# Selected attention inside the projection units of a two-layer streaming encoder

## The edit

All of selected attention moves into the projection units, in banks 4 to 7. Each unit takes a function that runs in its midst: on TensorE after the fourth of eight row blocks, on ScalarE and VectorE after their split of the next unit's weights. The selection rounds start in unit 3 rather than 7, with prompts and samples apart; softmax stands in units 7 and 8, the transposed weights in 9, the values in 10. After unit 11 and the transposes to `TM`, the stick-breaking logits of the prompts follow at once, head by head as banks 7, 5, 6, 4 come free. GpSimd's decays start after unit 7 and the sample logits, and its products come ahead of the load of the value cache. Some tiles get other places in SBUF.

```diff
@@ TensorE
-                def column_tiles(bank, hi, lo, ats, stride, nth):
+                def column_tiles(bank, hi, lo, ats, stride, nth, midway=None):
                     for f in range(KD):
+                        if f == KD // 2 and midway is not None:
+                            midway()
...
+                w_in_unit(0)
+                w_in_unit(1, gate_products)
+                w_in_unit(2, turn_kvi)
+                w_in_unit(3, index_prompts)
+                w_in_unit(4, turn_dsa_keys)
+                w_in_unit(5, index_samples)
+                sum_index_samples()
+                w_in_unit(6, dsa_prompts)
+                w_in_unit(7)
+                dsa_samples()
+                w_in_unit(8)
+                w_in_unit(9, turn_dsa_weights)
+                w_in_unit(10, dsa_values)
+                dsa_sample_values()
+                w_in_unit(11)
...
+                for h in range(HA):
+                    if h > 0:
+                        pe.wait_ge(mix_lo.sem, mix_lo.at(l, h))
+                    scores_prompt(h, SB_BANK[h], QA, lambda c: U[:, KA + c, :], z_mm)
                 pe.wait_ge(tm_act.sem, tm_act.at(l, TT))
                 pe.wait_ge(tm_dve.sem, tm_dve.at(l, TT))
-                pe.wait_ge(off_ready.sem, off_ready.at(l, 1))
-                scores_samples(qc_bd, ...).then_inc(z_mm.sem, 1)
-                attend_tail(0, dsa_w, dsa_sw, dsa_wT, dsa_swT, ...)
-                pe.wait_ge(mix_lo.sem, mix_lo.at(l, 3))
                 keys_T(1)
...
@@ ScalarE
+                w_in_unit(0, lambda: ada_pair(N_GAP1[l]))
+                w_in_unit(1, softplus)
+                w_in_unit(2, copy_kvi)
+                w_in_unit(3, relu_prompts)
+                w_in_unit(4, lambda: keys_T(0))
+                w_in_unit(5, relu_samples)
+                w_in_unit(6)
+                w_in_unit(7)
+                w_in_unit(8, exponentials)
+                w_in_unit(9, decays_and_dsa_weights)
+                w_in_unit(10, dsa_new_weights)
+                w_in_unit(11)
+                copy_tm(0)
+                copy_tm(1)
+                mix_prompts(0, 6, DSA_PV_BANK, 0)
+                mix_prompts(0, 6, DSA_PV_BANK, 1)
+                copy_tm(2)
+                mix_samples(0, 6)
+                act.wait_ge(tm_tr.sem, tm_tr.at(l, 2 * TT))
...
@@ VectorE
+                w_in_unit(0)
+                add_gap1()
+                w_in_unit(1, split_gate)
+                w_in_unit(2, sum_decays)
+                spread_queries()
+                w_in_unit(3, sum_index)
+                prompt_rounds(0)
+                w_in_unit(4, lambda: prompt_rounds(1, 2, 3))
+                prompt_rounds(4)
+                w_in_unit(5, select_own_weights)
+                read_sample_scores()
+                prompt_rounds(7)
+                w_in_unit(6, lambda: sample_rounds(0, 1, 2, 3))
+                sample_rounds(4)
                 dve.tensor_scalar(off[:], left[:], TAKEN_BELOW, LOGIT_OFF, ...).then_inc(off_ready.sem, 1)
+                w_in_unit(7, prompt_logits)
+                w_in_unit(8, prompt_weights)
+                sample_weights()
+                w_in_unit(9, copy_dsa_weights)
+                w_in_unit(10, spread_sb_queries)
+                w_in_unit(11)
+                copy_tm(0)
+                copy_tm(1)
+                mix_low_prompts(0, 6, DSA_PV_BANK, 0)
+                mix_low_prompts(0, 6, DSA_PV_BANK, 1)
+                copy_tm(2)
+                mix_low_samples(0, 6)
...
@@ GpSimd
                 pool.wait_ge(cum_ready.sem, cum_ready.at(l, 1))
-                pool.wait_ge(tm_act.sem, tm_act.at(l, 3))
-                pool.wait_ge(tm_dve.sem, tm_dve.at(l, 3))
                 pool.wait_ge(z_mm.sem, z_mm.at(l, 5))
+                pool.wait_ge(u_even.sem, u_even.at(l, 8))
+                pool.wait_ge(u_odd.sem, u_odd.at(l, 8))
...
```

More of the change, by code:

```diff
@@ new lines, in exponentials @@
+                def exponentials():
+                    act.wait_ge(neg_max_ready.sem, neg_max_ready.at(l, 1))
+                    for h in range(HA):
+                        for t, cols in enumerate((slice(0, P), slice(P, N))):
+                            ins = act.activation(dsa_w[:, h, cols], dsa_w[:, h, cols], ACT.Exp, scale=QSCALE,
+                                                 bias=small[:, 8 + 4 * t + h:9 + 4 * t + h],
+                                                 accum_out=small[:, 24 + 4 * t + h:25 + 4 * t + h])
+                    ins.then_inc(exp_ready.sem, 1)
+                    act.wait_ge(neg_max_ready.sem, neg_max_ready.at(l, 2))
+                    for i in range(PAIRS):
+                        ins = act.activation(dsa_sw[:, i, :], sample_logits(i), ACT.Exp, scale=QSCALE,
+                                             bias=small[:, 16 + i:17 + i], accum_out=small[:, 32 + i:33 + i])
+                    ins.then_inc(exp_ready.sem, 1)
@@ new lines, in decays_and_dsa_weights @@
+                def decays_and_dsa_weights():
+                    act.wait_ge(decay_ready.sem, decay_ready.at(l, 1))
+                    act.activation(q_in, k_in[:], ACT.Exp, scale=1.0 / GATE_TAU)
+                    act.activation(k_in[:], k_in[:], ACT.Exp, scale=-1.0 / GATE_TAU)
+                    act.activation(k_out, k_out, ACT.Exp, scale=1.0 / GATE_TAU)
+                    act.activation(decay[:], cumdecay[:], ACT.Exp, scale=1.0 / GATE_TAU).then_inc(decay_exp.sem, 1)
+                    for h in range(2):
+                        act.wait_ge(dsa_tr.sem, dsa_tr.at(l, h + 1))
+                        act.activation(dsa_wT[:, h, :], ps[:, 4 + h, 0:N], ACT.Copy)
+                    act.activation(dsa_swT[:, 0:2, :], ps[:, 4:6, N:N + P], ACT.Copy).then_inc(dsa_act_copied.sem, 1)
@@ L964, in attend_tail, with new_weights @@
+                def new_weights(ready):
+                    bank = (7, 3)[ready is wt_ready]
                     for i in range(PAIRS):
                         rows = slice(32 * i, 32 * i + 32)
[L966 to L970, removed]
+                        ins = act.activation(snT[rows, i, :], ps[rows, bank, 0:P], ACT.Copy)
+                    ins.then_inc(ready.sem, 1)
@@ L987, in _ @@
[L987 to L1006, removed]
@@ L1007, in _, with copy_tm @@
-                for n in range(7, NU // 2):
-                    w_in_unit(n)
-                for t in range(TT):
+                def copy_tm(t):
                     act.wait_ge(tm_tr.sem, tm_tr.at(l, 2 * t + 1))
                     act.activation(TM[:, t, 0:512], ps[:, 2 * t % 4, :], ACT.Copy).then_inc(tm_act.sem, 1)
[L1013 to L1027, removed]
@@ L1042, in _ @@
                 act.wait_ge(weights_ready.sem, weights_ready.at(l, 10))
-                attend_tail(1, 0, sb_wT, sb_swT)
+                for h in range(HA):
+                    act.wait_ge(wt_tr.sem, wt_tr.at(l, h + 1))
+                    act.activation(sb_wT[:, h, :], ps[:, SB_BANK[h], 0:N], ACT.Copy).then_inc(wt_ready.sem, 1)
+                act.wait_ge(wt_tr.sem, wt_tr.at(l, 5))
+                act.activation(sb_swT[:], ps[:, 2, :].rearrange("p (i r) -> p i r", r=P), ACT.Copy).then_inc(wt_ready.sem, 1)
+                act.wait_ge(wt_tr.sem, wt_tr.at(l, 6))
+                new_weights(wt_ready)
+                mix_prompts(1, 0, SB_PV_BANK, 0)
+                mix_prompts(1, 0, SB_PV_BANK, 1)
+                mix_samples(1, 0)
                 act.activation(U[:, RB:RB + 4, :], U[:, RB:RB + 4, :], ACT.Silu).then_inc(silu_r_ready.sem, 1)
@@ L1396, in _, with split_gate @@
-                dve.memset(score[0:CH, CH:P], NEG_MASKED)
-                dve.memset(score[0:CH, P + 3 * CH:N], NEG_MASKED)
-                dve.drain()
-                def select_eight(r):
-                    regions = ((0, P, N_SEL_P), (P, N, N_SEL_P), (N, N + NK, N_SEL_S))
+                def split_gate():
+                    dve.wait_ge(gate_mm.sem, gate_mm.at(l, 1))
+                    for c in range(2):
+                        ins = dve.tensor_scalar(gate_low[c], ps[:, 4 + c, 0:N], params_t[:, 124 + c:125 + c], 0.0, ALU.add, ALU.min)
+                    ins.then_inc(gate_split.sem, 1)
@@ new lines, in sum_decays @@
+                def sum_decays():
+                    dve.wait_ge(softplus_ready.sem, softplus_ready.at(l, 1))
+                    for c in range(2):
+                        dve.tensor_tensor(gate_low[c], gate_low[c], cumdecay[:, c, :], ALU.subtract)
+                    dve.drain()
+                    for c in range(2):
+                        ins = dve.tensor_tensor_scan(cumdecay[:, c, :], restart[:], gate_low[c], 0.0, ALU.mult, ALU.add)
+                    ins.then_inc(cum_ready.sem, 1)
@@ new lines, in spread_queries @@
+                def spread_queries():
+                    dve.wait_ge(u_even.sem, u_even.at(l, 3))
+                    dve.memset(snT, 0.0)
+                    dve.memset(qc_bd[:], 0.0)
+                    dve.memset(qi_bd[:], 0.0)
+                    dve.drain()
```

(146 more changed lines are left out.)

326 lines of the change are left out of this document (122 added, 204 removed).

## What the kernel has to compute

```python
(qa, ka, va, qb, kb, vb, rb, gb, qc, kc, vc, qi, ki, wi) = split(h @ w_in)
# A: stick-breaking attention, 4 heads x 64 (the samples also see a cache of 128 keys)
z = q @ k.T * DH_A ** -0.5
cum = cumsum(where(mask, log_sigmoid(-z), 0))
w = where(mask, exp(log_sigmoid(z) + cum[..., -1:] - cum), 0);  o_a = w @ v
# B: gated linear attention
log_a = log_sigmoid(gb @ w_gate + b_gate) / GATE_TAU
o_b = gla_recurrence(qb, kb, vb, log_a)        # then RMS norm, times silu(rb)
# C: selected attention (DSA), 4 query heads, one shared key and value head
score = sum_h(w_idx[h] * relu(q_idx[h] @ k_idx.T))    # admissible chunks only
keep = top_k(score, 64 for prompts, 36 for samples)
p = softmax(where(keep, qc @ kc.T * DH_C ** -0.5, -inf));  o_c = p @ vc
x = x + ga2 * rms_norm(concat(o_a, o_b, o_c) @ w_out)
```

## Where the time went without the edit

| what | before |
|---|---|
| time, median of 3 runs | 1734.57 us |
| the profiled execution, its own time | 1730.18 us |
| its span | 1728.2 us |
| granted TensorE clock, mean | 0.971 |
| TensorE busy | 1612.8 us, 93% |
| VectorE busy | 825.7 us, 48% |
| ScalarE busy | 580.1 us, 34% |
| GpSimd busy | 146.2 us, 8% |

### One profiled run, no edit

The page is one execution under the profiler, slowest core; times in us unless marked ns, Lnnn a source line. Parts: engine busy times, 40 slices in busy tenths (PEclk is TensorE's granted clock), DMA queues, the critical chain, the costliest instruction groups (busy, mean ns, idle before and its releaser), DMA issues.

```text
span 1728.2 us, 25759 instructions
## 1 busy us (share of the span) xinstructions
PE 1612.8 (93%) x10150; PEld 1464.1 (85%) x10150; DVE 825.7 (48%) x1145; ACT 580.1 (34%) x783; POOL 146.2 (8%) x227
## 2 busy tenths in 40 slices
PE   4999999999858899999999999999997688999998
PEld 3999998799847699998879999887986577999986
DVE  3443442544766734443364344336365676444424
ACT  4222222444243522232252222225344335223222
POOL 4000000010034000000010000001001420000000
PEclk8999999999968999999999999999998799999999
DMA  9676745553305477443557744455431262444332
GB/s 352 200 219 214 226 143 171 171 159 98 98 25 173 148 216 225 132 134 125 192 175 217 243 122 121 157 196 151 129 109 52 74 213 59 127 131 130 121 122 85
DMA packets 252693, 266.00 MB, mean 154 GB/s; under 512 B 11679, under 2 KB 216605, under 8 KB 252610
## 3 DMA queue, kind: packets, MB, share of 16 engines
q1 hardware_dynamic: 230512, 183.52, 35.5%
q0 software_dynamic: 22080, 81.26, 13.6%
q10 hardware_dynamic: 18, 0.04, 0.0%
HBM read 258.70 MB, written 6.09 MB: 153 GB/s over the span
## 4 chain that ended last, share of the span: by engine, by line
PE 81%; DVE 9%; ACT 4%; DVEq 2%; DMA 1%; issue 1%; SPq 1%; ACTq 0%
PE ps L1668 18%; PE ps L1670 17%; PE ps L1669 17%; PE ps L1711 7%; PE ps L1715 7%; PE ps L1713 7%; PE ps L1631 2%; DVE w_lo L1162 1%; DVE x L1201 1%; DMA w_ada_g<-in_w_ada_dram 1%; DVE qa_bd L1339 1%; ACT square_out L807 1%; PE ps L1899 1%; SPq L490 1%; PE ps L1728 0%
## 5 line engine op out<-in xcount | busy, mean ns | idle before, releaser
L1668 PE MATMUL ps<-act_hi,w_hi 128*128 128x384 f32 x1696 | 571.6, 337 | 4.2 <-DVE w_lo L1162 4.2
L1670 PE MATMUL ps<-act_hi,w_lo 128*128 128x384 f32 x1696 | 567.5, 335 | 0.0
L1669 PE MATMUL ps<-act_lo,w_hi 128*128 128x384 f32 x1696 | 567.1, 334 | 0.0
L1162 DVE TENSOR_TENSOR w_lo<-w_raw,w_hi 128x2048 fp32r<-128x2048 f32 x158 | 362.2, 2292 | 249.7 <-ACT w_hi L852 207.3
L1668 PEld LDWEIGHTS ps<-act_hi,w_hi 128*128 128x128 f32 x1696 | 318.5, 188 | 15.3 <-issue 9.4
L852 ACT ACTIVATE w_hi<-w_raw 128x2048 fp32r<-128x2048 f32 x128 | 245.3, 1917 | 227.4 <-PE ps L1715 226.8
L1669 PEld LDWEIGHTS ps<-act_lo,w_hi 128*128 128x128 f32 x1696 | 318.6, 188 | 0.0
L1670 PEld LDWEIGHTS ps<-act_hi,w_lo 128*128 128x128 f32 x1696 | 318.5, 188 | 0.0
L1238 DVE TENSOR_TENSOR hid_f<-silu_g,ps 128x384 f32<-128x384 f32 x88 | 48.8, 555 | 382.4 <-ACT silu_g L905 382.4
L905 ACT ACTIVATE silu_g<-ps 128x384 f32<-128x384 f32 x88 | 43.3, 492 | 552.8 <-PE ps L1670 552.8
L1711 PE MATMUL ps<-w_hi,hid_hi 128*128 128x512 f32 x528 | 163.9, 391 | 0.0
(11 more groups left out here) (377 smaller groups left out, 1503.4 us busy)
## 6 DMA issues: line engine op xcount, KB each, us to landing
w_raw<-in_w_ffn_in_dram SPq DMA_DIRECT2D x176, 512.0 KB, 5.1
w_ada_sb<-in_w_ada_dram POOLq DMA_DIRECT2D x45, 1024.0 KB, 6.3
w_raw<-in_w_ffn_out_dram SPq DMA_DIRECT2D x88, 512.0 KB, 4.1
w_raw<-in_w_in_dram SPq DMA_DIRECT2D x46, 512.0 KB, 4.7
w_ada_g<-in_w_ada_dram POOLq DMA_DIRECT2D x16, 1024.0 KB, 5.5
w_raw<-in_w_out_dram SPq DMA_DIRECT2D x16, 512.0 KB, 4.7
w_ada_g<-in_w_ada_dram SPq DMA_DIRECT2D x5, 1024.0 KB, 12.0
w_ada_s<-in_w_ada_dram POOLq DMA_DIRECT2D x3, 1024.0 KB, 9.8
```

Of the source, the lines that this page charges most:

```text
L1162: dve.tensor_tensor(w_lo[slot][:], w_raw[slot][:], w_hi[slot][:].bitcast(F32), ALU.subtract).then_inc(lo_ready.sem, 1)
L1668: pe.matmul(out, w, a, start=first, stop=False)
L1669: pe.matmul(out, w, al, start=False, stop=False)
L1670: return pe.matmul(out, wl, a, start=False, stop=last)
```

## Measured

Change in run time: -2.4%.

The kernel after takes 1692.16 us (median of 4 runs, 1689.26 to 1695.47) against 1734.55 us (median of 4, 1732.73 to 1735.18): 42.4 us less, ratio 0.9755, 95% interval 0.9734 to 0.9776. The forecast was 1689 us, range 1676 to 1706.

What follows compares the result with a forecast made beforehand. TensorE was taken to bound the projection units, a serial VectorE and ScalarE chain the stretch after. Per layer, 28 us off the tail less 5 to 6 gives about 22.5; two layers 45, so 1734.6 to 1689 us, range 1676 to 1706.

Steps and rivals of the forecast that it cites:

- The chain starts some 26 us sooner: After the last projection unit: selected attention's tail leaves, about 7 us remain, so the stick-breaking scan chain starts 26 us sooner per layer.
- The first head's scan loses 2 us: First stick-breaking scan, within the 13 us to the last weights: about 2 us less, as GpSimd's products move into the units.
- The units pay 8 us of TensorE work: Projection units: about 77 small TensorE operations enter, estimated at 8 us from sixteen transposes taking 1.75 us.
- New waits of 1 to 2 us, idle time partly filled: Projection units: late weights or splits may cost 1 to 2 us; about 3 us of TensorE idle time is partly filled.
- Net 5 to 6 us per layer for the units: Projection units: added operations and new waits, with idle time partly filled, were to cost 5 to 6 us net per layer.
- Nothing changes from the transposition of the stick-breaking weights on: Rest of the layer, from the stick-breaking weights' transposition on: claimed unchanged, no gain or loss.
- The way to the other side: Eleven later units: VectorE holds up TensorE 2.3 us each, 33 us per layer lost, about 1745 us; chance of slower 0.04.

## Review

### Why the prediction was right

Main cause: in the kernel before, the rest of selected attention stood between the last projection unit and the stick-breaking scans, and TensorE waited for it. From the last unit's copy to the mask that opens the first scan it was 33.18 us in layer 0 and 34.54 in layer 1; after the change it is 6.35 and 6.36. That is 55 us for both layers, of which the projection units take back 7.4 us per layer. Of the 33.18 us TensorE spent 13.0 waiting, most of them for the normalised weights (`dsa_w`) and the spread queries (`qa_bd`) of VectorE; its waits there, us in total, times, longest:

```profile
PE ps L1867 <- DVE dsa_w L1454: 6.2, 1, 6.2
PE ps L1858 <- DVE qa_bd L1339: 2.9, 1, 2.9
```

With the whole tail put back behind the last unit, and the units' new layout kept, the kernel took 1732.92 us, against 1734.11 before: ratio 0.9987, 0.9968 to 1.0005. The layout alone made the units 3.1 us shorter per layer there, but that tail was 4.3 us longer than the one before, since its sample logits had to wait for PSUM banks.

The sum is closer than its terms. For both layers the tail gave 3.5 us more than forecast (26 and 2 per layer), the units cost 3.8 more, the sample values came 2.8 later, and the gated attention of layer 0 came out 2.0 shorter, with a higher TensorE clock, which was not forecast. That these nearly cancel, and that one execution took 1689.26 us, is luck; the executions spread over 6 us (1689.26 to 1695.47).

- **The chain starts some 26 us sooner.** Right: 26.8 and 28.2 us. The prediction read the distance from one engine's timeline, 464.64 to 497.82, and named what would still stand in it (token transposes, three mixing copies, a table load, 7 us; measured 6.35).
- **The first head's scan loses 2 us.** Right: from the first mask to the start of the last weights it was 13.3 us and is 11.0, since GpSimd's products no longer run beside it. With only those products moved in the kernel before, it took 1723.22 us, 10.6 less (ratio 0.995, 0.9915 to 0.9984, so 3 to 15 us); with only them moved back in the kernel after, 1705.62, 13.5 more. So about a quarter of the gain could be had by exchanging two groups of GpSimd instructions, which the prediction did not say: it priced 2 us per layer for the scans and left the collision with the spreading of the queries (7.73 us) within the chain.
- **The units pay 8 us of TensorE work.** Too low: 10.3 us. The prediction counted about 77 operations at the 0.11 us of a transpose; the trace after shows 138 instructions more, because each fp32 matmul stands in it twice and a transpose once (61 matmuls twice and 16 transposes once are 138).
- **New waits of 1 to 2 us, idle time partly filled.** Better than forecast: no new wait, and idle time fell from 3.4 to 0.6 us per layer, nearly all of it. With the insertions at the start of their unit in place of midway, the kernel took 1697.68 us, 5.5 more, in four small waits.
- **Net 5 to 6 us per layer for the units.** Measured 7.4: the 10.3 us of work less the 2.9 of idle time. The prediction's own terms (8 of work, less at most 3 of idle time, plus 1 to 2 of waits) make 6 to 7 or more, so its sum was low as it stood. The term is 3.8 us too small for both layers, about the distance between 1689 and 1692, which the spread of the executions does not let one put down to it alone.
- **Nothing changes from the transposition of the stick-breaking weights on.** Nearly. The sample values that follow the prompt values came later by 0.9 us in layer 0 and 1.8 in layer 1, because TensorE's granted clock stayed low longer there. Windows of layer 0 before (two stretches, from the last weights' transposes on) and after (stretch and its length, busy us (instructions) of TensorE, its weight loads, VectorE, ScalarE and GpSimd, granted clock, DMA share, GB/s):

```profile
511.97:516.97 5.00, 4.95 (x37) 3.90 (x37) 0.43 (x2) 3.42 (x10) 0.00 (x0) 0.50 0.00 0
516.97:522.40 5.43, 4.59 (x36) 4.37 (x36) 0.43 (x2) 1.16 (x4) 0.00 (x0) 1.00 0.02 3
```

```profile
491.20:496.17 4.97, 4.94 (x37) 3.90 (x37) 0.42 (x1) 3.43 (x10) 0.00 (x0) 0.50 0.00 0
496.17:502.55 6.38, 5.54 (x37) 5.17 (x36) 0.42 (x1) 1.15 (x4) 0.00 (x0) 0.77 0.01 3
```

  The prompt values run at 0.50 of the clock (the level of 1.2 GHz) in both; the sample values had 1.00 (2.4 GHz) before and 0.77 on average after, that is both levels within the stretch. Against this, the gated attention of layer 0 was 2.0 us shorter after (23.59 us, 25.56 before), in layer 1 the same (23.56, 23.53): the 151 of its matmul records from 530.80 us on ran at a mean clock of 0.84 in 15.20 us before, and about the same 154 at 1.00 in 13.64 after.
- **The way to the other side**, VectorE holding up every unit by 2.3 us, did not happen. VectorE is busy for 70 of 114.6 us in the units after, and it splits the next unit's weights before it turns to selection, so the split was never late.

Parts of the change taken back one at a time: with the softmax half of selected attention, and with it the spreading of the queries and GpSimd's decays, put back behind the last unit, the kernel took 1705.97 us, 13.8 more than the kernel after; with the stick-breaking logits put back behind the cached keys, 1699.21, 7.1 more. So no single step gives more than about a third of the gain; the cause is the chain as a whole. These and the 13.5 of GpSimd's products make 34 and not 42. The prompt masks and their maxima are put back in none of the three and were not tested alone; that one step's cost depends on what else binds beside it is likely, but no run here separates the two.

### What to carry to other kernels

Where a stage has one engine at its limit and the next stage waits on a serial chain of the others, move the chain into the first stage, after the split or load that the busy engine needs next, and price it at the busy engine's own added work: here 7.4 us paid for 27 to 28 gained per layer ahead of the first scan. Let the busy engine do its small insertions midway in a large piece of work rather than between two, so that its operands have had half a piece of time to become ready (5.5 us here). And look for GpSimd's elementwise work beside VectorE's critical steps before rebuilding anything: moving it alone was about a quarter of the gain.

### What the runs showed of the hardware

VectorE's copies within SBUF, and its operations on two SBUF operands, can stand still while GpSimd's elementwise products follow one another: beside three products of 128x768 two masks of 128x128 took 6.37 us in place of 0.49, and four spreading copies 7.73 in place of the 0.93 of four copies of the same form inside a unit. It is not always so: beside products of 64x384 in unit 10 the split of the weights, with two SBUF operands as well, lost only 0.56 us:

```profile
453.70 2.85 DVE L1201 TENSOR_TENSOR w_lo<-w_raw,w_hi 128x2048 fp32r<-128x2048 f32 x1 [1.77 <-ACT w_hi L846]
```

A copy out of PSUM was not touched: 128x768 took 0.96 us beside such products and 0.96 us without. The Trainium skill ("GPSIMD Engine Reference", Key points) says that GpSimd shares its SBUF interfaces with VectorE and collides with instructions that have two SBUF inputs or use a two-port mode; for the masks, with two SBUF inputs, these traces agree, with the numbers above. Whether the spreading copies ran in such a mode no trace here shows.

TensorE's granted clock in a stage with the same code differs between executions. In the gated attention of layer 0, about the same 155 matmul records took 13.64 us at 1.00 in the kernel after, and 24.20 us at 0.51 in the profiled execution of the kernel with the logits behind the keys (1705.5 us, against a median of 1699.21 for that kernel). Windows of the two, the stretch just before and the stage itself, columns as in the windows above:

```profile
503.46:510.56 7.10, 5.51 (x95) 4.78 (x95) 3.31 (x11) 4.97 (x6) 6.55 (x10) 0.70 0.68 207
510.56:524.20 13.64, 12.59 (x154) 11.58 (x155) 9.47 (x29) 4.36 (x16) 2.82 (x5) 1.00 0.16 56
```

```profile
509.10:516.40 7.30, 5.12 (x94) 4.49 (x94) 3.93 (x13) 4.98 (x6) 6.74 (x10) 0.77 0.70 201
516.40:540.60 24.20, 24.17 (x155) 21.84 (x156) 9.33 (x28) 6.40 (x19) 6.79 (x10) 0.51 0.23 64
```

What TensorE did just before was almost the same in both (5.5 of 7.1 us busy, 5.1 of 7.3). Why the clock rose in one and not in the other is open. It shows in the times: among the timings of the kernel before, the longest execution has the lowest mean clock (1743.96 us at 0.958, where 1732.09 us had 0.968).
